# Attention scores of two heads at once on the row halves of the array, in a decoder block on eight cores

## The chip, the cores and the metric

The kernel runs on the 8 cores of one Trainium2 chip. Each core has its own engines: TensorE (PE in the rows, its weight loads PEld), VectorE (DVE), ScalarE (ACT), GpSimd (POOL) and SyncE (SP), which here issues the weight transfers. The cores run the same program on different tokens and exchange nothing. The metric is the device time of one execution, set by the slowest core.

## The reference

One layer of a decoder, cut to what matters (`D` = 1024, feed-forward width 2816, 12 heads of 64 in 3 groups of 4):

```
x = x + 1/2 * (silu(h @ w1_gate) * (h @ w1_up)) @ w1_down        # h = rms(x)
u = rms(x);   q, k, v, z, qm, gates = u @ w_in                   # gates: 3 x 1024, sigmoid
# A: group g of (window, dilation) = (128,1), (512,4), (2048,16), head h of 4
logits = q_gh @ k_gh.T / 8 + bias_gh          # -1e30 where no key
o_g, lse_g = softmax(logits) @ v_gh, logsumexp(logits)
a = sum_g softmax_g(lse_g) * o_g              # the three groups of a head slot merge
# B: trailing means over 2/4/8/16 positions of z, minus z, a linear map per group
# C: attention of qm (4 heads of 128) into 256 memory tokens
x = x + (sum_b sigmoid(gate_b) * (branch_b @ w_ob)) @ w_out
x = x + 1/2 * (silu(h @ w2_gate) * (h @ w2_up)) @ w2_down
y = rms(x)
```

The keys, values and pooling inputs of the tokens are outputs too, and one decode token per core goes through the same layer against its caches ("self" in the names).

## The kernel before

**Work.** A core computes 130 own columns (128 prompt tokens, a spare one and its decode token); the first feed-forward part and the k, v and z projections it computes for up to 704 columns, since neighbours' keys are needed. Weights come as tiles of 128 x 1024 f32 (512 KB), numbered in the order of use, through a ring of 14 slots. SP issues the transfers (L628) when a slot is free.

**Parts.** A tile that multiplies many columns is split. ACT makes the high part (f32 with shortened mantissa, L1047), DVE the low part in bf16 (L1293), and for some tiles ACT the bf16 top of the high part (L1052). The job then runs one f32 pass (L657) and two bf16 passes (L664, L665). A tile that multiplies only the 130 own columns multiplies the f32 values as they are (L976), which the hardware runs as two records for each matmul. The gate jobs of the second feed-forward part (`gate2`) are split: eight f32 matmuls over 260 columns, the high and the low part of `h` side by side (L965), and eight bf16 ones over 130 (L968).

**The list of jobs.** All projections are one list of jobs: mem_k, mem_v, k, q, v, z, qm, gate, pool, branch, out, gate2/up2, down2. Each engine walks through this list in order; nothing is scheduled at run time. `j` is a job's number, `s` the number counted from the first z job. Results rotate over four PSUM banks, and DVE or ACT takes each from its bank before PE may write it again. Splits of later tiles stand between the jobs in each engine's order, at places a planner works out (`FETCH_HIGH`, `FETCH_LOW`); `splits.until` issues them.

**The attention.** Its pieces hang on jobs from `s` = 0 on, by hand-written tables. Head `h` occupies five jobs: `HEAD_SCORES` (0, 5, 10, 15) three matmuls with 64 rows, one for each group, into PSUM banks 4, 5 and 6 (L777). DVE then scales them and adds the bias rows (L1423, four segments), takes the row maximum over 1280 logits (L1427), ACT the exponential (L1172), DVE divides (L1434), PE transposes at `HEAD_TURN` (4, 9, 14, 19) in ten 128x128 pieces (L784), ACT copies them out (L1191), and after two heads `pair_weigh` (11, 21) multiplies by the values of both heads, each on one column half of the array (L799). The decode token's pieces stand at `s` = 1 (scores), 4 (turn, L829) and 7 (weigh, L843 and L846), the memory attention's at 22, 28 and 31. Bias rows come by DMA that POOL issues (L1743) and masks (L1751).

**Around the first k job.** DVE's program has the split of tile K2 and then the reductions and reciprocals: first `small` values, then the reciprocal of the 704 root-mean-squares (L1558). ACT made the roots of `v` ahead of them (L1233). The tile K2 lands in slot `X_SLOT`, `x_full` in the rows.

**The end.** `out` (L995) gives the second residual; its mean square is summed by `own_sum` on DVE (L1519, seven of eight squares) and by two matmuls on PE (L891, L893). The same closes the kernel after `down2`, and `x_own` and `rstd` lead to the output.

Of the kernel before, what the change touches and what calls it, by code (L numbers as in the profile page):

```python
# [31 lines left out]
P = 128  # L32
# [177 lines left out]
HEAD_SCORES = tuple(PACE * h for h in range(HG))  # L210
HEAD_TURN = tuple(PACE * h + 4 for h in range(HG))
PAIR_WEIGH = tuple(PACE * h + 6 for h in range(1, HG, 2))
SELF_SCORES, SELF_TURN, SELF_WEIGH = 1, 4, 7
MEM_SCORES, MEM_TURN, MEM_WEIGH = 22, 28, 31
GATE_AFTER = (FILL + MEM_TURN + 1, FILL + MEM_WEIGH + 1, FIRST["branch"])
# [20 lines left out]
SLOT_FROM = (0,) * RING + (T_K + 2, T_OB + 4, T_GU2 + 8, T_GU2 + 9, T_Z + HEAD_SCORES[3] + 6, T_Z + PAIR_WEIGH[1] + 7,  # L236
# [3 lines left out]
              K_SLOT: FILL + HEAD_SCORES[3], V_SLOT: FILL + PAIR_WEIGH[1], U_SLOTS[0]: FIRST["z"] - 1,  # L240
# [3 lines left out]
def in_parts(t):  # L244

    return t >= T_DOWN2 or t >= T_GU2 and (t - T_GU2) % 2 == 0


def place_tiles():

    slots, before, count, last = [], [], [], [None] * len(SLOT_FROM)
    uses = [0] * len(SLOT_FROM)
    for t in range(NT):
        free = [n for n in range(len(SLOT_FROM)) if SLOT_FROM[n] <= t < SLOT_UNTIL[n]]
        if in_parts(t):
            free.remove(K_SLOT)
# [27 lines left out]
def job_time(job):  # L284

    if job.kind in ("mem_k", "mem_v", "z"):
        return 3.9
    if job.kind == "k":
        return 3.9 * job.at[3] / 384
    if job.kind == "v":  # L290
        return 2.8
    if job.kind == "branch":
        return 0.22 * BRANCH_K[job.at[0]]
    if job.kind == "down2":
        return 4.2
    if job.kind == "gate2":
        return 1.5
    return 0.3 if job.kind == "pool" else 1.8
# [23 lines left out]
def paced(fetch):  # L322


    out = []
    for j, (job, t) in enumerate(zip(JOBS, fetch)):
        if j >= FIRST["gate2"] - 1:
            room = {"out": 0, "gate2": 1, "up2": job.at[0] % 2, "down2": 3}[job.kind]
            n = out[-1]
# [44 lines left out]
def decoder_step(nc, i, o):  # L374
    with ExitStack() as ctx:
# [30 lines left out]
        u_own = sb("u_own", [P, KD, NOWN])  # L406
        ident = sb("ident", [P, P])
# [176 lines left out]
        def _(sp):  # L584
# [18 lines left out]
            for t in range(2, NT):  # L603
                n = SLOT[t]
                if BEFORE[t] is not None:
                    tile_released(sp, BEFORE[t])
                elif n == X_SLOT:
                    sp.wait_ge(u_low, 2 * KD)
                    sp.wait_ge(sem("own_kept"), 1)
                elif n == M_SLOTS[0]:  # L610
                    sp.wait_ge(sem("sm_weighed"), 1)
                elif n == K_SLOT:
                    sp.wait_ge(sem("scored"), HG)
# [23 lines left out]
        def _(pe):  # L637
# [10 lines left out]
            def ready(t):  # L648
                if not is_split(t):
                    pe.wait_ge(w_in[SLOT[t]], 16 * (USES[t] + 1))  # L650
                else:
                    pe.wait_ge(w_split_low, split_count(t))
                    if T_MEMK <= t < T_GU2:
                        pe.wait_ge(w_top, split_count(t) - T_MEMK)
# [112 lines left out]
            def head_scores(h):  # L767
                if h == 0:
# [4 lines left out]
                else:  # L773
                    pe.wait_ge(sem("turned_taken"), 3 * h)
                part = slice(DH * (h % 2), DH * (h % 2) + DH)
                for g in range(NG):
                    last = pe.matmul(ps[:, 4 + g, 0:KEYS[g]], q[part, 2 * g + h // 2, 0:P],  # L777
                                     kt[part, h // 2, KT_AT[g]:KT_AT[g] + KEYS[g]], start=True, stop=True)
                last.then_inc(sem("scored"), 1)

            def head_turn(h):
                pe.wait_ge(sem("normal"), h + 1)
                for n in range(LG_W // P):
# [104 lines left out]
            def own_stat(n, bank):  # L888
# [3 lines left out]
                pe.wait_ge(sem("squared2"), KD * (n + 1))  # L892
                pe.matmul(ps[:, bank, 0:NOWN], mean[:, :], sq2[:, KD - 1, :], start=False, stop=True  # L893
                          ).then_inc(sem("meaned"), 1)

            for j, job in enumerate(JOBS):
# [63 lines left out]
                elif job.kind == "gate2":  # L960
# [66 lines left out]
                if s in HEAD_SCORES:  # L1027
                    head_scores(HEAD_SCORES.index(s))
# [15 lines left out]
        def _(act):  # L1044
# [4 lines left out]
            def top_one(t):  # L1049
                if T_MEMK <= t < T_GU2:  # L1050
# [164 lines left out]
            for j, job in enumerate(JOBS):  # L1215
# [19 lines left out]
                for h in range(HG):  # L1235
                    if s == HEAD_SCORES[h] + 1:
# [51 lines left out]
        def _(dve):  # L1288
# [127 lines left out]
            def head_top(h):  # L1416
                row, raw = logits[:, h % 2, :], bias[:, h % 2, :]
                dve.wait_ge(sem("scored"), h + 1)
                dve.wait_ge(sem("bias_made"), h + 1)
                if h >= 2:  # L1420
                    dve.wait_ge(sem("turned"), 3 * (h - 1))
                for at, keys, _, g in SEGMENTS:
                    dve.scalar_tensor_tensor(row[:, at:at + keys], ps[:, 4 + g, at - LG_AT[g]:at - LG_AT[g] + keys], DH ** -0.5,  # L1423
                                             raw[:, at:at + keys][:, ::-1], ALU.mult, ALU.add)
                at = SEGMENTS[0][0] + SEGMENTS[0][1]
# [90 lines left out]
            def own_sum(n):  # L1516

                dve.wait_ge(sem("squared2"), KD * (n + 1) - 1)
                dve.tensor_reduce(ssum[:, n * NOWN:(n + 1) * NOWN], sq2[:, 0:KD - 1, :].rearrange("p k t -> p t k"), AX_X, ALU.add  # L1519
# [22 lines left out]
            for j, job in enumerate(JOBS):  # L1542
                splits.until(FETCH_LOW[j])
                at, s, bank = job.at, j - FILL, job_bank(j)
                if j == FIRST["mem_k"]:
                    dve.wait_ge(sem("mem_rooted"), 1)
                    dve.reciprocal(mem_rstd, mem_rstd)
                    order.then_wait(dve.reciprocal(mem_col, mem_col))
                if j == FIRST["k"]:
# [8 lines left out]
                    order.then_wait(dve.reciprocal(rstd[:, :], rstd[:, :]))  # L1558
                    dve.wait_ge(sem("own_kept"), 1)
                if FIRST["k"] <= j < FIRST["k"] + 4:  # L1560
                    for k in range(2):
                        own_u(2 * (j - FIRST["k"]) + k)
                dve.wait_ge(job_done, j + 1)
# [35 lines left out]
                elif job.kind == "gate":  # L1599
                    if at[0] == 0:  # L1600
                        dve.wait_ge(sem("ss_turned"), 1)
                    dve.tensor_copy(gates[:, at[0], :], own_src).then_inc(job_taken, 1)
# [16 lines left out]
                elif job.kind == "out":  # L1619
# [4 lines left out]
                    if d == KD - 1:  # L1624
                        u2_low(d)
                        own_sum(0)
                elif job.kind == "down2":
# [6 lines left out]
                    if d == KD - 2:  # L1634
                        own_sum(1)
# [29 lines left out]
                for h in range(HG):  # L1665
                    if s == HEAD_SCORES[h]:
                        head_top(h)
                    if s == HEAD_SCORES[h] + 2:
                        head_normal(h)
                if j == FIRST["v"] - 1:  # L1670
# [27 lines left out]
        def _(gp):  # L1698
# [36 lines left out]
            def head_rows(h):  # L1735
                if h >= 2:
                    gp.wait_ge(sem("topped"), h - 1)
# [3 lines left out]
                for n, (at, keys, _, _) in enumerate(SEGMENTS):  # L1741
                    row = rows_dram[h, ROW_AT[n]:ROW_AT[n] + ROW_LEN[n]]
                    gp.dma_start(bias[:, h % 2, at:at + keys], bass.AP(row.tensor, row.offset, [[1, P], [1, keys]])  # L1743
                                 ).then_inc(sem(f"bias_in{h % 2}"), 16)

            def head_mask(h):
                gp.wait_ge(sem(f"bias_in{h % 2}"), 16 * len(SEGMENTS) * (h // 2 + 1))
                gp.wait_ge(sem("exists_in"), 16)
                for at, keys, _, _ in SEGMENTS:
                    to = bias[:, h % 2, at:at + keys]  # L1750
                    ins = gp.tensor_tensor(to, to, exists[:, at:at + keys], ALU.add)  # L1751
                ins.then_inc(sem("bias_made"), 1)

            def head_bias(h):
                head_rows(h)
                head_mask(h)
# [18 lines left out]
            for h in range(2):  # L1775
                head_rows(h)
            for h in range(2):
                store_v(h)
                head_mask(h)
# [4 lines left out]
            head_bias(2)  # L1784
            head_rows(3)
# [3 lines left out]
            head_mask(3)  # L1789
# [214 lines left out]
```

## Time and profile before

| | us |
|---|---|
| median of 3 runs (lowest to highest) | 858.28 (858.01 to 859.39) |
| the profiled execution | 858.24 |
| its span, slowest core (core 1) | 856.4 |
| spans of cores 0 to 7 | 850.5, 856.4, 850.6, 854.5, 849.1, 854.4, 852.6, 848.7 |
| TensorE busy, core 1 | 839.8 (98% of the span) |

The span goes from the first to the last instruction of a core; 1.84 us of the profiled execution lie outside it. Times in the rows below are us from the span's start.

### The profile page before, as it was taken

The page shows a single profiled execution, that of the slowest core. Times are in us where ns is not written, and L with a number is a line of the kernel's source. Part 1 is how long each engine was busy: PE and PEld are TensorE (multiplying, and loading weights), DVE is VectorE, ACT ScalarE, POOL GpSimd, SP SyncE. Part 2 cuts the span into 40 slices and gives each one's busy share as a digit, 9 for nine tenths or more (in the row PEclk, how much of TensorE's full clock was granted, in tenths as well). Part 3 has the DMA queues.
Part 4 walks back from the last instruction along what each step waited for, and adds up shares of the span by engine and source line. Part 5 has one row for each costly group of instructions (what it writes and reads, how often), then busy time and mean ns, then how long its engine had stood idle before and what let it go on. Part 6 is the DMA issues. An engine that isn't in the chain of part 4 may idle for free.

```text
span 856.4 us, 14409 instructions; the slowest of 8 cores (848.7 to 856.4 us)
## 1 busy us (share of the span) xinstructions
PE 839.8 (98%) x6216; PEld 677.5 (79%) x6216; DVE 494.8 (58%) x767; ACT 305.7 (36%) x454; POOL 69.8 (8%) x100
## 2 busy tenths in 40 slices
PE   8999999999999999999999999899999999999996
PEld 6777777777777777666667678598788899999995
DVE  5966444444344444755766798624633334586787
ACT  5532112121211212333344567333412130765673
POOL 0800000000000000000002000003436100000000
PEclk9999999999999999999999999999999999999998
DMA  8322112222221222222223234659677779899992
GB/s 248 103 75 75 68 56 74 76 75 74 74 69 61 69 74 74 74 74 74 75 70 104 98 99 132 230 184 274 204 205 213 238 229 324 256 312 312 312 312 96
DMA packets 51103, 125.13 MB, mean 146 GB/s; under 512 B 4379, under 2 KB 22955, under 8 KB 50751
## 3 DMA queue, kind: packets, MB, share of 16 engines
q1 hardware_dynamic: 47808, 112.31, 40.9%
q0 software_dynamic: 2944, 11.19, 4.5%
q10 hardware_dynamic: 288, 0.72, 0.4%
q8 instruction: 49, 0.80, 0.4%
q14 instruction: 14, 0.11, 0.0%
HBM read 119.29 MB, written 4.91 MB: 145 GB/s over the span
## 4 chain that ended last, share of the span: by engine, by line
PE 85%; DVE 7%; DMA 3%; ACT 3%; issue 1%; SPq 0%; DVEq 0%; ACTq 0%
PE ps L657 14%; PE ps L664 14%; PE ps L665 13%; PE ps L976 12%; PE ps L739 6%; PE ps L743 6%; PE ps L744 6%; PE ps L965 2%; PE ps L990 2%; PE ps L929 1%; DMA hid_full<-in_w_stream 1%; DMA x_full<-in_w_stream 1%; PE ps L777 1%; DVE w_low_half L1293 1%; PE ps L968 1%; PE ps L942 1%
## 5 line engine op out<-in xcount | busy, mean ns | idle before, releaser
L664 PE MATMUL ps<-u_half,w_low_half 128*128 128x352 bf16 (+4 forms) x768 | 232.4, 315 | 0.6 <-DVE u_half L1314 0.6
L665 PE MATMUL ps<-u_half,w_low_half 128*128 128x352 bf16 (+4 forms) x736 | 220.8, 313 | 0.0
L1293 DVE TENSOR_TENSOR w_low_half<-w_low_full,w_high 128x1024 bf16<-128x1024 f32 x99 | 125.9, 1274 | 64.3 <-ACT w_high L1047 64.3
L657 PE MATMUL ps<-u,w_high 128*128 128x352 f32 (+4 forms) x768 | 151.0, 338 | 4.9 <-ACT w_low_half L1052 2.9
L657 PEld LDWEIGHTS ps<-u,w_high 128*128 128x128 f32 x768 | 124.0, 189 | 11.4 <-DVE hid_full L1573 3.3
L1047 ACT ACTIVATE w_high<-w_low_full 128x1024 fp32r<-128x1024 f32 x99 | 103.4, 1050 | 50.9 <-DMA w_low_full<-in_w_stream 50.6
L664 PEld LDWEIGHTS ps<-u_half,w_low_half 128*128 128x128 bf16 x768 | 75.4, 98 | 48.4 <-issue 2.5
L743 PE MATMUL ps<-u_half,w_low_half 128*128 128x352 bf16 x336 | 104.4, 318 | 0.0
L744 PE MATMUL ps<-u_half,w_low_half 128*128 128x352 bf16 x336 | 102.6, 312 | 0.0
L739 PE MATMUL ps<-u,w_high 128*128 128x352 f32 x336 | 101.2, 382 | 0.0
L665 PEld LDWEIGHTS ps<-u_half,w_low_half 128*128 128x128 bf16 x736 | 72.4, 98 | 33.1 <-issue 0.7
L1125 ACT ACTIVATE act_tmp<-act_tmp 128x704 f32<-128x704 f32 x22 | 17.4, 790 | 216.8 <-DVE act_tmp L1369 210.7
L739 PEld LDWEIGHTS ps<-u,w_high 128*128 128x128 f32 x336 | 57.0, 190 | 8.6
L976 PE MATMUL ps<-u_own,w_low_full 128*128 128x130 f32 x480 | 60.1, 281 | 0.0
L976 PEld LDWEIGHTS ps<-u_own,w_low_full 128*128 128x128 f32 x480 | 57.0, 194 | 1.6 <-issue 1.5
L743 PEld LDWEIGHTS ps<-u_half,w_low_half 128*128 128x128 bf16 x336 | 32.5, 97 | 29.7
L1369 DVE TENSOR_TENSOR act_tmp<-ps,rstd 128x704 f32<-128x704 f32 x20 | 17.8, 891 | 63.4 <-PE ps L665 63.4
L1118 ACT ACTIVATE u<-hid_full 128x704 fp32r<-128x704 f32 x42 | 30.9, 782 | 58.7 <-PE ps L744 55.7
L1298 DVE CAST w_low_half<-w_high 128x1024 bf16<-128x1024 f32 x64 | 50.3, 786 | 2.2
L744 PEld LDWEIGHTS ps<-u_half,w_low_half 128*128 128x128 bf16 x336 | 33.3, 99 | 8.6
L1348 DVE TENSOR_TENSOR u_half<-hid_full,u 128x704 bf16<-128x704 f32 x42 | 38.7, 920 | 0.0
L1375 DVE TENSOR_TENSOR hid_full<-ps,rstd 128x704 f32<-128x704 f32 x20 | 17.7, 885 | 35.2 <-PE ps L665 35.2
(370 smaller groups left out, 1141.4 us busy)
## 6 DMA issues: line engine op xcount, KB each, us to landing
w_low_full<-in_w_stream SPq DMA_DIRECT2D x138, 512.0 KB, 3.9
hid_full<-in_w_stream SPq DMA_DIRECT2D x32, 512.0 KB, 9.9
u_full<-in_w_stream SPq DMA_DIRECT2D x18, 512.0 KB, 9.6
x_full<-in_w_stream SPq DMA_DIRECT2D x14, 512.0 KB, 8.5
gates_full<-in_w_stream SPq DMA_DIRECT2D x5, 512.0 KB, 5.2
x_full<-in_x SPq DMA_DIRECT2D x6, 352.0 KB, 8.9
out_k<-hid_full POOLq DMA_DIRECT2D x1, 1284.0 KB, 5.6
w_low_full<-in_w_stream SPq DMA_DIRECT2D x4, 256.0 KB, 9.0
```

The lines of the kernel that those rows point to most:

```text
L657: pe.matmul(out, w[0], act[:, k, 0, cols], start=first, stop=False)
L664: pe.matmul(out, w[1], act16[:, k, 1, cols], start=False, stop=False)
L665: return pe.matmul(out, w[2], act16[:, k, 0, cols], start=False, stop=last)
L739: pe.matmul(out, weight(t, 4 * e + b // 2)[0], hid_parts(first + e)[0][:, cols], start=n == 0 and e == 0, stop=False)
L743: pe.matmul(out, w[1], parts[:, 1, cols], start=False, stop=False)
L744: last = pe.matmul(out, w[2], parts[:, 0, cols], start=False, stop=n == FT // 2 - 1 and e == 1)
L976: last = pe.matmul(own_out, own_weight(job.tiles[0], k), u_own[:, k, :], start=k == 0, stop=k == KD - 1)
L1047: act.activation(tile_high[SLOT[t]], tile_raw[SLOT[t]], ACT.Copy).then_inc(w_split_high, 1)
L1118: act.activation(hid_parts(e)[0], hid_f[:, f, :], ACT.Copy).then_inc(hs_high, 1)
L1293: low = dve.tensor_tensor(tile_low[SLOT[t]], tile_raw[SLOT[t]], tile_high[SLOT[t]].bitcast(F32), ALU.subtract)
L1298: dve.tensor_copy(tile_high16[SLOT[t]], tile_high[SLOT[t]].bitcast(F32)).then_inc(w_split_low, 1)
L1348: dve.tensor_tensor(pair[:, 0, :], hid_f[:, e % FT, :], part.bitcast(F32), ALU.subtract).then_inc(hs_low, 1)
```

## The change

The three score matmuls of a head become three pairs: at `s` = 0, 1, 2 for heads 0 and 1, and at 10, 11, 12 for heads 2 and 3, group `s` of both heads goes at once, head 0's 64 rows on the lower and head 1's on the upper row half of the array, into two PSUM banks. Everything behind (bias, maximum, exponential, turn, weigh) gets new places, and the bias rows are fetched and masked group by group. Beside this, 11 of the 24 gate jobs are split in parts like `gate2`, for which `u` is kept in parts too (made at `s` = 8 and 9); the reciprocals at the first k job stand ahead of K2's split; `own_sum` adds six squares and stands earlier; slots and fetches of the tiles follow the new places.

```
+PAIR_SCORES = tuple(2 * PACE * c for c in range(HG // 2))
+SCORE_BANKS = ((4, 5), (6, 4), (5, 6))
+HEAD_EXP = tuple(2 * PACE * (h // 2) + 2 + h % 2 for h in range(HG))
+HEAD_NORMAL = tuple(2 * PACE * (h // 2) + 3 + h % 2 for h in range(HG))
+HEAD_TURN = tuple(2 * PACE * (h // 2) + 6 + 2 * (h % 2) for h in range(HG))
+PAIR_WEIGH = tuple(2 * PACE * c + 10 for c in range(HG // 2))
 ...
 def in_parts(t):
+    if T_GATE <= t < T_POOL:
+        return t - T_GATE in (2, 3, 4, 12, 13, 14, 15)
+    if T_POOL < t < T_OB:
+        return (t - T_POOL) % 2 == 1
     return t >= T_DOWN2 or t >= T_GU2 and (t - T_GU2) % 2 == 0
 ...
+            def pair_scores(c, g):
+                if g:
+                    pe.wait_ge(sem("biased"), 2 * NG * c + (1, 3)[g - 1])
+                elif c:
+                    pe.wait_ge(sem("turned_taken"), 6 * c)
...
+                for half in range(2):
+                    part = slice(DH * half, DH * half + DH)
+                    last = pe.matmul(ps[:, SCORE_BANKS[g][half], 0:KEYS[g]], q[part, 2 * g + c, 0:P],
+                                     kt[part, c, KT_AT[g]:KT_AT[g] + KEYS[g]], start=True, stop=True)
                 last.then_inc(sem("scored"), 1)
 ...
+                elif job.kind == "gate" and in_parts(job.tiles[0]):
+                    if at[0] == FIRST_PARTS:
+                        pe.wait_ge(sem("u_own_low"), 1)
+                        pe.wait_ge(sem("u_own_topped"), 1)
+                    both = ps[:, bank, 0:2 * NOWN].rearrange("p (s t) -> p s t", s=2)
+                    for k in range(KD):
+                        pe.matmul(both, weight(job.tiles[0], k)[0], u[:, k, :, OWN], start=k == 0, stop=False)
+                    for k in range(KD):
+                        last = pe.matmul(own_out, weight(job.tiles[0], k)[1], u_own_top[:, k, :], start=False,
+                                         stop=k == KD - 1)
 ...
+                if s == HEAD_TURN[1]:
+                    act.wait_ge(sem("u_own_made"), KD)
+                    act.activation(u[:, :, 0, OWN], u_own[:, :, :], ACT.Copy).then_inc(sem("u_own_high"), 1)
+                    act.activation(u_own_top[:, :, :], u_own[:, :, :], ACT.Copy).then_inc(sem("u_own_topped"), 1)
 ...
+                if s == HEAD_TURN[1] + 1:
+                    dve.wait_ge(sem("u_own_high"), 1)
+                    dve.tensor_tensor(u[:, :, 1, OWN], u_own[:, :, :], u[:, :, 0, OWN].bitcast(F32),
+                                      ALU.subtract).then_inc(sem("u_own_low"), 1)
 ...
             for j, job in enumerate(JOBS):
-                splits.until(FETCH_LOW[j])
...
                 if j == FIRST["k"]:
                     dve.wait_ge(sem("state_in"), 16)
...
                     order.then_wait(dve.reciprocal(rstd[:, :], rstd[:, :]))
+                splits.until(FETCH_LOW[j])
 ...
+                if job.kind in ("out", "down2") and at[0] == KD - 1:
+                    own_sum(("out", "down2").index(job.kind))
```

**DVE at the first k job.** The rows stand in program order; `rstd` is the reciprocal of the 704 roots, `x_half` the low part of tile K2, `u_own` the own columns of `u`. Before:

```order
L1569 TENSOR_SCALAR hid_full<-ps,small 128x256
L1293 TENSOR_TENSOR x_half<-x_full,x 128x1024
L1552 TENSOR_REDUCE small<-state 128x1 x4
L1555 RECIPROCAL small<-small 128x20
L1556 RECIPROCAL small<-small 2x2
L1558 RECIPROCAL rstd<-rstd 128x704
L1507 SCALAR_TENSOR_TENSOR u_own<-x_own,gain,rstd 128x130 x2
```

And now:

```order
L1614 TENSOR_SCALAR hid_full<-ps,small 128x256
L1588 TENSOR_REDUCE small<-state 128x1 x4
L1591 RECIPROCAL small<-small 128x20
L1592 RECIPROCAL small<-small 2x2
L1594 RECIPROCAL rstd<-rstd 128x704
L1329 TENSOR_TENSOR x_half<-x_full,x 128x1024
L1549 SCALAR_TENSOR_TENSOR u_own<-x_own,gain,rstd 128x130 x2
```

The long reciprocal has moved from behind K2's split to ahead of it.

**DVE from the third z job to the first qm job (`s` = 2 to 4).** `hid_full<-ps,x_full` is scores plus bias, `hid_full<-ps,rstd` the take of a z job, `gates_full` holds the decode token's logits, whose turn on PE waits for the last row. Before:

```order
L1594 TENSOR_TENSOR hid_full<-ps,rstd 128x328
L1433 RECIPROCAL small<-small 128x1
L1434 TENSOR_SCALAR hid_full<-hid_full,small 128x1280
L1594 TENSOR_TENSOR hid_full<-ps,rstd 128x328
L1473 RECIPROCAL small<-small 4x1
L1474 TENSOR_SCALAR gates_full<-gates_full,small 4x387
```

And now:

```order
L1461 SCALAR_TENSOR_TENSOR hid_full<-ps,x_full 128x512 x2
L1468 MEMSET hid_full 128x1
L1469 TENSOR_REDUCE small<-hid_full 128x1
L1470 TENSOR_SCALAR small<-small 128x1
L1468 MEMSET hid_full 128x1
L1469 TENSOR_REDUCE small<-hid_full 128x1
L1470 TENSOR_SCALAR small<-small 128x1
L1639 TENSOR_TENSOR hid_full<-ps,rstd 128x328
L1475 RECIPROCAL small<-small 128x1
L1476 TENSOR_SCALAR hid_full<-hid_full,small 128x1280
L1515 RECIPROCAL small<-small 4x1
L1516 TENSOR_SCALAR gates_full<-gates_full,small 4x387
```

The third group's bias and the maxima of two heads now stand between the z jobs, ahead of the decode token's row.

**ACT and DVE around the second turn (`s` = 8 and 9).** On ACT, `u_full<-ps` are copies of transposed weights of head 1, L1079 the high part of a tile. ACT now:

```order
L1223 ACTIVATE u_full<-ps 128x256
L1274 ACTIVATE u<-u_own 128x8x130
L1275 ACTIVATE u_own_top<-u_own 128x1040
L1079 ACTIVATE w_high<-w_low_full 128x1024
L1204 ACTIVATE hid_full,small<-hid_full,small 128x1280 x2
```

and before, with nothing between the copies and the next exponential:

```order
L1191 ACTIVATE u_full<-ps 128x256 x2
L1191 ACTIVATE u_full<-ps 128x128
L1191 ACTIVATE u_full<-ps 128x384
L1191 ACTIVATE u_full<-ps 128x256
L1172 ACTIVATE hid_full,small<-hid_full,small 128x1280
```

On DVE, `gates_full<-ps` takes a gate job's result, and L1720 is the low part of `u_own`. DVE now:

```order
L1650 COPY gates_full<-ps 128x130
L1503 COPY q_spread<-qm 128x4
L1329 TENSOR_TENSOR w_low_half<-w_low_full,w_high 128x1024
L1650 COPY gates_full<-ps 128x130
L1720 TENSOR_TENSOR u<-u_own,u 128x8x130
L1573 TENSOR_REDUCE gates_full<-ps 128x130
```

The split of a gate tile (L1079 on ACT, L1329 on DVE) stands between the parts of `u` on both engines; before, no split stood in this stretch.

## Rows read from the trace of the kernel before

**Rows 1.** Windows, core 1: busy us (instructions) PE to POOL, clock, DMA share, GB/s.

```profile
744.00:840.00 96.00, 95.78 (x957) 93.56 (x956) 74.72 (x141) 62.15 (x117) 0.00 (x0) 1.00 0.99 311
```

**Rows 2.** Timeline, TensorE, core 1, k jobs: start, us, instructions, [idle before].

```profile
545.62 0.33 PE L665 MATMUL ps<-u_half,x_half 128*128 128x386 bf16 x1
548.85 1.79 PE L657 MATMUL ps<-u,w_high 128*128 128x386 f32 x8 [2.91 <-ACT w_low_half L1052]
```

**Rows 3.** Timeline, VectorE, core 1, the same stretch.

```profile
539.21 1.23 DVE L1293 TENSOR_TENSOR x_half<-x_full,x 128x1024 bf16<-128x1024 f32 x1 [4.99 <-ACT x L1047]
...
540.83 4.54 DVE L1558 RECIPROCAL rstd<-rstd 128x704 f32<-128x704 f32 x1
```

**Rows 4.** Timeline, ScalarE, core 1, the same stretch.

```profile
534.74 0.24 ACT L1233 ACTIVATE small<-ps,eps 2x2 f32<-2x2 f32 x1
538.12 1.06 ACT L1047 ACTIVATE x<-x_full 128x1024 fp32r<-128x1024 f32 x1 [3.14 <-DMA x_full<-in_w_stream]
```

**Rows 5.** Timeline, VectorE, core 7, the same place of the program.

```profile
534.39 1.23 DVE L1293 TENSOR_TENSOR x_half<-x_full,x 128x1024 bf16<-128x1024 f32 x1 [2.08 <-ACT x L1047]
```

**Rows 6.** Windows, core 1, behind the k jobs' wait, columns as in rows 1.

```profile
550.00:560.00 10.00, 10.00 (x67) 7.30 (x66) 4.56 (x9) 3.06 (x3) 0.00 (x0) 0.83 0.17 54
```

**Rows 7.** Timeline, TensorE, core 1, a turn, a head's scores, what follows.

```profile
626.71 1.25 PE L784 MATMUL ps<-ident,hid_full 128*128 128x128 f32 x10
...
630.23 2.41 PE L777 MATMUL ps<-hid_full 64*128 64x384 f32 x6
632.57 2.06 PE L976 MATMUL ps<-u_own,x_full 128*128 128x130 f32 x16
634.46 1.95 PE L976 MATMUL ps<-u_own,w_low_full 128*128 128x130 f32 x16
636.25 0.73 PE L843 MATMUL ps<-s_turned,hid_full 128*128 128x2 f32 x6
```

**Rows 8.** Timeline, TensorE, core 1: column halves, and the full array.

```profile
651.78 2.40 PE L799 MATMUL ps<-u_full,hid_full 128*64 128x128 f32 x40
654.11 2.06 PE L976 MATMUL ps<-u_own,w_low_full 128*128 128x130 f32 x16
...
696.08 1.95 PE L876 MATMUL ps<-u_full,hid_full 128*128 128x128 f32 x16
697.87 1.84 PE L883 MATMUL ps<-s_turned,u_full 128*128 128x1 f32 x16
```

**Rows 9.** Timeline, TensorE, core 1: a gate2 job and the up2 jobs around.

```profile
754.99 1.20 PE L965 MATMUL ps<-hid 128*128 128x260 f32 x8
756.03 0.64 PE L968 MATMUL ps<-hid_half 128*128 128x130 bf16 x8
756.51 2.00 PE L976 MATMUL ps<-u_own,hid_full 128*128 128x130 f32 x16
758.27 1.19 PE L965 MATMUL ps<-hid 128*128 128x260 f32 x8
```

**Rows 10.** Timeline, VectorE, core 1, head 0's chain.

```profile
612.71 1.68 DVE L1423 SCALAR_TENSOR_TENSOR hid_full<-ps,x_full 128x192 f32<-128x192 f32 x4 [1.07 <-PE ps L777]
...
614.43 1.49 DVE L1427 TENSOR_REDUCE small<-hid_full 128x1 f32<-128x1280 f32 x1
...
621.68 0.50 DVE L1594 TENSOR_TENSOR hid_full<-ps,rstd 128x328 f32<-128x328 f32 x1 [2.34 <-PE ps L665]
...
622.28 0.89 DVE L1434 TENSOR_SCALAR hid_full<-hid_full,small 128x1280 f32<-128x1280 f32 x1
625.12 0.50 DVE L1594 TENSOR_TENSOR hid_full<-ps,rstd 128x328 f32<-128x328 f32 x1 [1.95 <-PE ps L665]
```

**Rows 11.** Timeline, ScalarE, core 1: copies of a turn; a 128x1040 operation.

```profile
627.34 1.55 ACT L1191 ACTIVATE u_full<-ps 128x384 f32<-128x384 f32 x6 [5.64 <-PE ps L784]
...
707.35 1.07 ACT L1261 ACTIVATE gates_full<-gates_full 128x1040 f32<-128x1040 f32 x1 [12.13 <-DVE gates_full L1602]
```

**Rows 12.** Timeline, VectorE, core 1, the end.

```profile
847.16 1.85 DVE L1519 TENSOR_REDUCE ssum<-x_full 128x130 f32<-128x910 f32 x1 [0.38 <-ACT x_full L1283]
```

More of the change, by code:

```diff
@@ L209 @@
 PACE = 5
-HEAD_SCORES = tuple(PACE * h for h in range(HG))
-HEAD_TURN = tuple(PACE * h + 4 for h in range(HG))
-PAIR_WEIGH = tuple(PACE * h + 6 for h in range(1, HG, 2))
+PAIR_SCORES = tuple(2 * PACE * c for c in range(HG // 2))
[4 more added lines that the diff above has]
+PAIR_WEIGH = tuple(2 * PACE * c + 10 for c in range(HG // 2))
 SELF_SCORES, SELF_TURN, SELF_WEIGH = 1, 4, 7
 MEM_SCORES, MEM_TURN, MEM_WEIGH = 22, 28, 31
+FIRST_PARTS = 2
 GATE_AFTER = (FILL + MEM_TURN + 1, FILL + MEM_WEIGH + 1, FIRST["branch"])
@@ L255, in place_tiles @@
         if in_parts(t):
-            free.remove(K_SLOT)
+            free = [m for m in free if m != K_SLOT]
         n = min(free, key=lambda m: (-1 if last[m] is None else last[m], m))
@@ L295, in job_time @@
         return 4.2
-    if job.kind == "gate2":
+    if job.kind == "gate2" or job.kind == "gate" and in_parts(job.tiles[0]):
         return 1.5
@@ L326, in paced @@
     for j, (job, t) in enumerate(zip(JOBS, fetch)):
-        if j >= FIRST["gate2"] - 1:
+        room = None
+        if job.kind in ("qm", "gate"):
+            room = 1 if j - FILL > HEAD_TURN[-1] or (j - FILL) % (2 * PACE) in (6, 7, 9) else 0
+        elif job.kind == "pool":
+            room = 0
+        elif j >= FIRST["gate2"] - 1:
             room = {"out": 0, "gate2": 1, "up2": job.at[0] % 2, "down2": 3}[job.kind]
+        if room is not None:
             n = out[-1]
@@ L891, in own_stat @@
                 pe.matmul(ps[:, bank, 0:NOWN], mean[:, :], ssum[:, n * NOWN:(n + 1) * NOWN], start=True, stop=False)
-                pe.wait_ge(sem("squared2"), KD * (n + 1))
-                pe.matmul(ps[:, bank, 0:NOWN], mean[:, :], sq2[:, KD - 1, :], start=False, stop=True
-                          ).then_inc(sem("meaned"), 1)
+                for d in (KD - 2, KD - 1):
+                    pe.wait_ge(sem("squared2"), KD * n + d + 1)
+                    last = pe.matmul(ps[:, bank, 0:NOWN], mean[:, :], sq2[:, d, :], start=False, stop=d == KD - 1)
+                last.then_inc(sem("meaned"), 1)
             for j, job in enumerate(JOBS):
@@ L1026, in _ @@
                     pair_weigh(PAIR_WEIGH.index(s))
-                if s in HEAD_SCORES:
-                    head_scores(HEAD_SCORES.index(s))
+                for c in range(HG // 2):
+                    if PAIR_SCORES[c] <= s < PAIR_SCORES[c] + NG:
+                        pair_scores(c, s - PAIR_SCORES[c])
                 if s == SELF_SCORES:
@@ L1413, in _, with head_biased, head_top @@
             splits.until(T_MEMK + 3)
[L1416 to L1419, printed above, removed]
+            def head_biased(h, g):
+                row, raw, bank = logits[:, h % 2, :], bias[:, h % 2, :], SCORE_BANKS[g][h % 2]
+                dve.wait_ge(sem("scored"), NG * (h // 2) + g + 1)
+                dve.wait_ge(sem(f"bias_made{h % 2}"), NG * (h // 2) + g + 1)
                 if h >= 2:
                     dve.wait_ge(sem("turned"), 3 * (h - 1))
[L1422 to L1425, printed above, removed]
+                for at, keys, _, group in SEGMENTS:
+                    if group == g:
+                        last = dve.scalar_tensor_tensor(row[:, at:at + keys], ps[:, bank, at - LG_AT[g]:at - LG_AT[g] + keys],
+                                                        DH ** -0.5, raw[:, at:at + keys][:, ::-1], ALU.mult, ALU.add)
+                last.then_inc(sem("biased"), 1)
+            def head_top(h):
+                row, at = logits[:, h % 2, :], SEGMENTS[0][0] + SEGMENTS[0][1]
+                dve.wait_ge(sem("biased"), NG * (h // 2 + 1) * 2)
                 order.then_wait(dve.memset(row[:, at:at + 1], NEG))
@@ L1558, in _ @@
                     order.then_wait(dve.reciprocal(rstd[:, :], rstd[:, :]))
+                splits.until(FETCH_LOW[j])
+                at, s, bank = job.at, j - FILL, job_bank(j)
+                if j == FIRST["k"]:
                     dve.wait_ge(sem("own_kept"), 1)
+                if j == FIRST["mem_k"]:
+                    dve.wait_ge(sem("mem_rooted"), 1)
+                    dve.reciprocal(mem_rstd, mem_rstd)
+                    order.then_wait(dve.reciprocal(mem_col, mem_col))
                 if FIRST["k"] <= j < FIRST["k"] + 4:
@@ L1601, in _ @@
                         dve.wait_ge(sem("ss_turned"), 1)
-                    dve.tensor_copy(gates[:, at[0], :], own_src).then_inc(job_taken, 1)
+                    if in_parts(job.tiles[0]):
+                        both_parts(gates[:, at[0], :], src).then_inc(job_taken, 1)
+                    else:
+                        dve.tensor_copy(gates[:, at[0], :], own_src).then_inc(job_taken, 1)
                 elif job.kind == "pool":
@@ L1733, in _, with parts_of, head_rows @@
             gp.dma_start(exists, i["exists"].partition_broadcast(P)).then_inc(sem("exists_in"), 16)
-            def head_rows(h):
+            def parts_of(g):
+                return [n for n, segment in enumerate(SEGMENTS) if segment[3] == g]
+            def head_rows(h, g):
                 if h >= 2:
-                    gp.wait_ge(sem("topped"), h - 1)
+                    gp.wait_ge(sem("biased"), 2 * g + h % 2 + 1)
                 else:
@@ L1775, in _ @@
             for h in range(2):
-                head_rows(h)
+                for g in range(NG):
+                    head_rows(h, g)
             for h in range(2):
                 store_v(h)
-                head_mask(h)
+                for g in range(NG):
+                    head_mask(h, g)
             gp.dma_start(inv, i["inv_count"].partition_broadcast(P)).then_inc(sem("inv_in"), 16)
             store_v(2)
-            head_bias(2)
-            head_rows(3)
+            for g in range(NG):
+                for h in (2, 3):
+                    head_rows(h, g)
             gp.wait_ge(sem("v_row_made"), 1)
@@ L1788, in _ @@
                 gp.dma_start(o["v_new"][:, g * GW:(g + 1) * GW], v_new(g)).then_inc(stored, 16)
-            head_mask(3)
+            for g in range(NG):
+                for h in (2, 3):
+                    head_mask(h, g)
             store("z", z, FIRST["qm"])
```

60 lines of the change are left out of this document (25 added, 35 removed).

## The prediction

> **What bounds the kernel now.** The slowest core, core 1, takes 856.4 of 858.24 us, and TensorE is busy for 98% of it, so first come the windows, to see where TensorE waits for something and where the end is set. From 744 us on the transfers are saturated (share 0.99, 311 GB/s) and TensorE is busy throughout [rows 1]: that part streams its weights at the rate of the memory and can't be shortened by this change; but it begins when the job list gets there, so what is saved or lost ahead of it shifts the end one for one.
>
> Ahead of it TensorE has one real wait on core 1, in the timeline of the k jobs: 3.1 us from the last record of K2 (545.62 plus its spacing of 0.16) to 548.85 [rows 2]. VectorE shows why. It splits K2 at 539.21 and then runs the 4.54 us reciprocal ahead of K3's split [rows 3]. Before K2's split it was idle for 4.99 us, since the tile came late: ScalarE began its high part only at 538.12, after a wait for the transfer, though the roots were done at 534.98 [rows 4]. On core 7 the tile came early and the split stood at 534.39 [rows 5]; so the wait belongs to the cores where K2 is late, and these have the long spans. Behind the wait TensorE ran at the lower clock: the window from 550 to 560 has a granted clock of 0.83 [rows 6], that is about a third of 10 us at 1.2 instead of 2.4 GHz, which costs half of it, 1.7 us.
>
> In the attention's stretch TensorE's rows follow each other without a gap [rows 7, 8], so every matmul there is on the path, while VectorE and ScalarE have gaps of 2 to 6 us, and in one place 12 [rows 10, 11].
>
> **The change part by part** (core 1, minus is a gain).
>
> *Reciprocals ahead of K2's split.* They now run in the idle time: from 535.2 (roots at 534.98, then the small ones) plus 4.54, to 539.8; K2's split follows, 0.6 later than its 539.21, or 1.0 with the hand-overs between the small operations. TensorE reached K2 with no slack, so it waits 0.6 to 1.2 there; I take 0.9. K3's split then has nothing long ahead of it: the 3.1 us go, and with them the 1.7 us of low clock. -3.1 + 0.9 - 1.7 = **-3.9** (bounds -4.2, and -1.9 if the new wait brings the low clock too). On cores with an early K2 the split waits for the reciprocal instead and 0.5 to 1 is lost; they have 5.8 us or more to spare (spans near 850).
>
> *Scores in pairs.* A head's three matmuls, six records, occupy 630.23 to 632.57, 2.34 us, and the gate job behind them takes 1.89 instead of the 1.79 of the next one [rows 7]: 2.44 a head, 9.76 for four. At the rate of a full-array f32 matmul (16 records of 128 columns in 697.87 - 696.08 = 1.79 us, 0.87 ns a column [rows 8]) the 2560 columns take 2.24, so at least 0.2 of the 2.44 is for entering and leaving the half-array form. Row halves side by side aren't in the trace. The nearest rows are the column halves of `pair_weigh`: 40 records of 128 columns in 654.11 - 651.78 = 2.33 us, 0.058 a record where the full array needs 0.112 [rows 8], so two halves run at once. I take that for row halves: two pairs of heads at 2.2, and six entries at 0.2 to 0.3 instead of four: 4.4 + 1.5 = 5.9, **-3.8**. Bounds: -4.2, and, with the halves one after the other, +0.7 (four times 2.24 and six entries at 0.25), up to +2.8 if each half enters by itself (twelve entries at 0.3).
>
> The Trainium skill (TensorEngine Tiling (Array Packing), Key Properties) says that changing the tiling mode drains TensorE, which speaks against cutting four events into six. The row has it: 0.2 to 0.3 an event, in the sum at 0.5 for the two more; the rule gives no reason to take more.
>
> *Eleven gate jobs in parts.* A plain gate takes 1.79 [rows 7]. In the second feed-forward part a job in parts and a plain one take together 758.27 - 754.99 = 3.28 [rows 9], against 3.58 for two plain ones: 0.30 a job, times 11 = **-3.3**. Bounds: 1.79 less the part's own 1.52 (756.51 - 754.99), 0.27, -3.0; and -4.4 at 0.4, if runs of parts save the change of form between jobs. The added splits, 1.05 on ScalarE and 1.2 on VectorE a tile, lie in those engines' gaps, except one (below). Without that cover each would cost TensorE up to its own length.
>
> *Third z job, decode token's turn (`s` = 4).* Behind the third pair of scores VectorE has the two heads' third group (2 x 0.67, as 512 of the 1280 columns of 1.68), two maxima (2 x 1.49 and about 0.15 for small operations each), a z job's take (0.50), head 0's division (0.89, a reciprocal of about 0.1 ahead, since 622.28 follows a take that began at 621.68), and only then the decode token's over 387 columns (some 0.5 with its reciprocal, an estimate from the 0.89 for 1280): 6.7 us. TensorE in that time has a z job (3.44, between two takes) and a qm job (1.79): 5.2 [rows 7, 10]. A new wait of **+1.5**; 0.9 to 2.3 as the exponential, which division 0 needs, comes early or late. Before, that row followed the take at 625.12 and was done before the turn of head 0 ended (626.71 + 1.25).
>
> *`u` in parts (`s` = 8 to 10).* From the end of the turn of head 1: ScalarE's copies end 0.9 later (627.34 + 1.55 against 626.71 + 1.25 [rows 7, 11]); then two operations over 1040 columns (2 x 1.05 [rows 11]) and a gate tile's high part (1.05); VectorE splits that tile (1.23 [rows 3]), takes gate 1 (0.3) and makes `u`'s low part (as a split, 1.23). 6.8 us, for which gate 2 waits on TensorE. TensorE has only gate 1 (1.8 to 1.9) in between. A new wait of **+4.9**; queued behind it are pair_weigh and the second pair's scores, the whole path. Lower bound +2.4, if the tile's split were out of the way. After a wait of 2.91 us the low clock came once [rows 2, 6]; after 4.9 I take it again: **+1.7** (0 if not).
>
> *The end.* `own_sum` takes 1.85 for seven squares at 847.16, ahead of the last take [rows 12]. Six take 1.85 x 6/7 = 1.6, and it starts earlier by what the seventh square was late (0.38 of idle): **-0.5** (0 to -0.7). After `out` the same sum now stands ahead of the last `out` take; what it gains on PE's last wait it gives to that take: 0. The new slots and fetch order may bring a tile of the saturated stream one place later, which is 1.7 (512 KB at 311 GB/s [rows 1]); the last `out` job still frees the slots that open it, so I take **+0.3** (0 to 1.7).
>
> Sum: -3.9 - 3.8 - 3.3 + 1.5 + 4.9 + 1.7 - 0.5 + 0.3 = -3.1. Core 1 comes to 853.3. Cores without the late tile have the same without the first term, about +0.8: core 6, at 852.6 in the table with a short wait of its own, comes to about 853, so core 1 or 6 sets the time: 858.24 - 3.1 = **855.1 us**. The profiled execution stands 0.04 under the median of before, so the forecast needs no correction.
>
> **The rivals.**
>
> *The halves take turns (slower).* If the two row halves of a pair run one after the other, the scores cost 0.7 to 2.8 more instead of 3.8 less, and the sum is +1.4 to +3.5: 859.6 to 861.7, in the middle 860.7. Place: the six pairs. It decides at the spacing of a pair's records: 0.16 a record and below is the forecast, 0.32 (a head's 384 columns before) this. For it: each f32 matmul is two records here, and nothing in the trace shows two row halves. Against it: the column halves. The Trainium skill (TensorEngine Tiling (Array Packing), Key Properties) says that different tiles can load and multiply in parallel, which is against it too. With records that overlap in part, halfway: about 857.5.
>
> *The wait for `u` is shorter or leaves the clock alone.* Without the low clock 853.4; with the wait at its lower bound too, 851 to 852, where core 6 sets the time. For it: the low clock is seen after one wait and needn't follow another.
>
> *More low clock.* The 1.5 us wait at `s` = 4 or the 0.9 at K2 bring it too, 1.7 each: 856.8 to 858.5, no change that can be told. For it: behind the tiny matmuls at 636.25 [rows 7], with no wait at all, the clock also fell, so it takes little.
>
> *The parts and pairs don't matter* because the stream sets the end: against it [rows 1], the stream starts when slots come free, and those wait for the jobs.
>
> **How the numbers follow.** Measurements of this kernel can tell about 0.2%, 1.7 us, from no change: faster is below 856.6, slower above 860.0. Chances: the forecast, 854 to 856.5, 0.40; shorter wait or no low clock, 851 to 854, 0.20; more low clock or half overlap, 856.5 to 860, 0.28; halves in turn, above 860, 0.12. Faster 0.60, same 0.28, slower 0.12. The range of 8 in 10 leaves out the outer part of the first and the last: 852.0 to 859.3.
>
> **What would show it.** K: the reciprocal starts near 535.2, TensorE waits about 0.9 before K2 and not before K3, and the clock from 550 to 560 is 1.0. Scores: the two halves of a pair start within a few ns, three groups of about 0.9, 0.9 and 1.1 us at six places. Gates: jobs in parts 1.5 long. New waits of TensorE: the decode token's turn for VectorE's L1516 (1.5), gate 2 for L1720 (4.9), with a low clock behind the latter. End: the last sum 1.6 long. The forecast fails if the pairs' halves take turns, if gate 2 waits 2 us less or more than 4.9, or if more of the short waits bring the low clock.

## The result, and the profile after

The changed kernel takes 867.9 us (median of 5 runs, 863.46 to 883.19) against 858.15 for the kernel before (5 runs, 857.26 to 859.39): a ratio of 1.0097, 95% interval 1.0080 to 1.0113. One of the five, 883.19, is a slow execution in which cores 0 and 1 had a granted clock of 0.96; this ratio, and all times and ratios of the experiments below, leave such executions out, and without it the median is 866.6. The kernel is 1% slower, where 855.1 was forecast and 852.0 to 859.3 given as the range. The profiled execution took 868.41; its slowest core is core 0 with a span of 866.6 (core 1: 859.6).

Where the time went shows on core 0 between its first scores and its first `out` job. In the kernel before (start, duration, instructions):

```profile
605.56 2.41 PE L777 MATMUL ps<-hid_full 64*128 64x384 f32 x6
...
720.07 2.18 PE L995 MATMUL ps<-hid_full,w_low_full 128*128 128x130 f32 x18
```

and in the changed kernel:

```profile
609.30 0.92 PE L795 MATMUL ps<-hid_full 64*128 64x384 f32 x4
610.14 1.47 PE L672 MATMUL ps<-u,gates 128*128 128x328 f32 x8
...
619.96 1.13 PE L795 MATMUL ps<-hid_full 64*128 64x512 f32 x4
621.02 1.47 PE L672 MATMUL ps<-u,w_high 128*128 128x328 f32 x8
624.57 1.95 PE L1007 MATMUL ps<-u_own,u_full 128*128 128x130 f32 x16
632.61 0.47 PE L849 MATMUL ps<-ident,gates_full 4*128 4x4 f32 x3 [6.09 <-DVE gates_full L1516]
...
656.09 2.07 PE L997 MATMUL ps<-u,w_high 128*128 128x260 f32 x8 [4.80 <-DVE u L1720]
...
687.31 1.25 PE L997 MATMUL ps<-u,x 128*128 128x260 f32 x8
688.40 0.64 PE L999 MATMUL ps<-u_own_top,x_half 128*128 128x130 bf16 x8
688.85 1.22 PE L997 MATMUL ps<-u,w_high 128*128 128x260 f32 x8
...
734.60 1.62 PE L1026 MATMUL ps<-hid_full,w_low_full 128*128 128x130 f32 x13
```

The stretch was 114.5 us and is 125.3, 10.8 more. On core 1, the slowest core before, it was 114.5 as well:

```profile
610.26 2.41 PE L777 MATMUL ps<-hid_full 64*128 64x384 f32 x6
...
724.73 3.52 PE L995 MATMUL ps<-hid_full,w_low_full 128*128 128x130 f32 x30
```

So from slowest core to slowest core (856.4 to 866.6) 1.0 us was gained ahead of the scores, 10.8 lost in the stretch and 0.3 lost behind it.

The four records of a pair's first group take 0.84 (610.14 - 609.30), where two halves in turn would take 1.28 for the columns alone at the prediction's 0.32 a record: the halves do run side by side. But TensorE, which did not wait here before, waits 6.1 us for the decode token's row (L1516) and 4.8 for `u`'s low part (L1720), ahead of gate 2, the first gate job in parts.

VectorE and GpSimd show what the first wait is made of. VectorE, core 0, behind the third pair of scores:

```profile
624.32 1.49 DVE L1469 TENSOR_REDUCE small<-hid_full 128x1 f32<-128x1280 f32 x1
...
625.91 0.49 DVE L1639 TENSOR_TENSOR hid_full<-ps,rstd 128x328 f32<-128x328 f32 x1
626.31 0.15 DVE L1475 RECIPROCAL small<-small 128x1 f32<-128x1 f32 x1
626.50 5.54 DVE L1476 TENSOR_SCALAR hid_full<-hid_full,small 128x1280 f32<-128x1280 f32 x1
631.97 0.15 DVE L1515 RECIPROCAL small<-small 4x1 f32<-4x1 f32 x1
632.15 0.41 DVE L1516 TENSOR_SCALAR gates_full<-gates_full,small 4x387 f32<-4x387 f32 x1
632.49 0.27 DVE L1643 COPY qm<-ps 128x130 f32<-128x130 f32 x1
632.69 0.14 DVE L1475 RECIPROCAL small<-small 128x1 f32<-128x1 f32 x1
632.86 0.89 DVE L1476 TENSOR_SCALAR hid_full<-hid_full,small 128x1280 f32<-128x1280 f32 x1
```

GpSimd, core 0, the masks of heads 2 and 3:

```profile
624.76 6.57 POOL L1808 TENSOR_TENSOR x_full<-x_full,act_tmp 128x192 f32<-128x192 f32 x8
631.28 0.88 POOL L1813 DMA_DIRECT2D out_z<-hid_full  x1
```

Head 0's division takes 5.54 us, head 1's, the same operation, 0.89 as before [rows 10]. The long one starts inside GpSimd's eight mask additions and ends 0.7 behind the last of them. The change puts the masks of both heads in one run here. In the kernel before, on core 1, head 2's ran from 625.80 to 629.31, behind head 0's division [rows 10], and head 3's from 644.31.

The clock is the third loss. Windows of core 0 in which TensorE is busy throughout, columns as in [rows 1], before:

```profile
630.00:640.00 10.00, 10.00 (x74) 9.94 (x73) 3.26 (x8) 1.45 (x2) 5.47 (x10) 0.83 0.56 176
```

and after:

```profile
632.61:638.61 6.00, 6.00 (x36) 5.96 (x37) 2.53 (x5) 1.18 (x3) 5.43 (x9) 0.59 0.69 228
644.00:649.00 5.00, 5.00 (x30) 4.98 (x30) 0.37 (x2) 0.12 (x1) 0.61 (x3) 0.66 0.13 51
656.09:662.09 6.00, 6.00 (x51) 5.70 (x53) 0.43 (x1) 0.00 (x0) 0.00 (x0) 0.55 0.27 87
```

The missing share of the clock times the length is what the lower level (1.2 GHz) costs: before 0.17 x 10 = 1.7; after 0.41 x 6 + 0.34 x 5 + 0.45 x 6 = 2.5 + 1.7 + 2.7 = 6.9. The first and the last of these windows begin where the two waits end. The one in the middle lies behind the decode token's tiny matmuls (L863, L866), without any wait, and the 1.7 of the kernel before lies at the same place.

### The profile page after: what moved, and what is told of

Its sections match the earlier page's. It is cut to its first block, busy times and chain, and to the rows that moved or that the text cites. A ratio compares the mean times of both kernels' runs of the same rounds, so it can differ in the third digit from the quotient of the medians.

```text
span 866.6 us, 14465 instructions; the slowest of 8 cores (855.2 to 866.6 us)
## 1 busy us (share of the span) xinstructions
PE 840.0 (97%) x6220; PEld 678.6 (78%) x6220; DVE 515.0 (59%) x779; ACT 317.3 (37%) x467; POOL 70.8 (8%) x100
## 4 chain that ended last, share of the span: by engine, by line
PE 83%; DVE 9%; ACT 4%; DMA 3%; issue 1%; DVEq 0%; SPq 0%; ACTq 0%
PE ps L672 15%; PE ps L679 14%; PE ps L680 14%; PE ps L1007 9%; PE ps L754 6%; PE ps L758 6%; PE ps L759 6%; PE ps L986 2%; DMA w_low_full<-in_w_stream 2%; PE ps L1021 2%; DVE w_low_half L1329 2%; PE ps L950 1%; PE ps L963 1%; PE ps L964 1%; PE ps L989 1%; PE ps L997 1%
## 5 line engine op out<-in xcount | busy, mean ns | idle before, releaser
L1329 DVE TENSOR_TENSOR w_low_half<-w_low_full,w_high 128x1024 bf16<-128x1024 f32 x106 | 136.7, 1292 | 75.8 <-ACT w_high L1079 75.6
L1079 ACT ACTIVATE w_high<-w_low_full 128x1024 fp32r<-128x1024 f32 x106 | 110.7, 1051 | 58.0 <-DMA w_low_full<-in_w_stream 58.0
L1007 PE MATMUL ps<-u_own,w_low_full 128*128 128x130 f32 x384 | 50.0, 288 | 0.0
L1007 PEld LDWEIGHTS ps<-u_own,w_low_full 128*128 128x128 f32 x384 | 47.5, 201 | 0.1
```

Source lines behind the costliest of these rows:

```text
L1007: last = pe.matmul(own_out, own_weight(job.tiles[0], k), u_own[:, k, :], start=k == 0, stop=k == KD - 1)
L1079: act.activation(tile_high[SLOT[t]], tile_raw[SLOT[t]], ACT.Copy).then_inc(w_split_high, 1)
L1329: low = dve.tensor_tensor(tile_low[SLOT[t]], tile_raw[SLOT[t]], tile_high[SLOT[t]].bitcast(F32), ALU.subtract)
```

## The experiments

Two theories of the long division stood against each other: that GpSimd's masks hold it up, and that something beside it does, as the exponential of head 1 that ScalarE runs at the same time (626.25 to 627.6) over the neighbouring logits. Ratios are to the kernel before, run in turn with each kernel on the same chip; their intervals are 95%.

**Masks later.** GpSimd waits until both divisions are done:

```
+            gp.wait_ge(sem("normal"), 2)
             for g in range(NG):
                 for h in (2, 3):
                     head_mask(h, g)
```

> The changed kernel with one wait more on GpSimd: the masks of heads 2 and 3 start only when VectorE has divided heads 0 and 1. Theory (VectorE's division of head 0 is held up by GpSimd's mask additions): the division takes 0.9 us instead of 5.5, TensorE's wait before the decode token's turn falls from 6.1 to about 1.6 us, low clock behind it gets shorter by one phase, and the time falls by 5 to 7 us, to about 861 to 863. Rival (the division is slow for another cause, as the exponential of head 1 beside it on ScalarE): division 5.5 us, wait 6.1 us, time as that of the changed kernel, 865 to 868.

Measured 857.6 us, ratio 1.0007 (0.9994 to 1.0019). By the two ratios (1.0097 and 1.0007) this is 7.7 us below the changed kernel, a little more than expected. VectorE, core 0:

```profile
622.53 0.15 DVE L1475 RECIPROCAL small<-small 128x1 f32<-128x1 f32 x1
622.72 0.89 DVE L1476 TENSOR_SCALAR hid_full<-hid_full,small 128x1280 f32<-128x1280 f32 x1
```

TensorE's waits there (total, times, longest):

```profile
PE ps L997 <- DVE u L1720: 4.4, 1, 4.4
PE ps L849 <- DVE gates_full L1516: 1.4, 1, 1.4
```

The division takes 0.89 with head 1's exponential still beside it: that rival falls. The wait is 1.4, on all eight cores, and no low clock follows it directly on any of them.

**Parts of `u` early.** They are made behind the decode token's turn instead of behind head 1's:

```
-                if s == HEAD_TURN[1]:
+                if s == SELF_TURN:
                     act.wait_ge(sem("u_own_made"), KD)
...
-                if s == HEAD_TURN[1] + 1:
+                if s == SELF_TURN + 1:
                     dve.wait_ge(sem("u_own_high"), 1)
```

> The changed kernel with the parts of u made after the decode token's turn (ScalarE at s = 4, VectorE at s = 5) instead of at s = 8 and 9. Theory (gate 2 waits only for the chain copies, parts of u, tile split, low part): the wait of 4.8 us at gate 2 goes, with one or two low-clock phases, and the time falls by 5 to 8 us, to about 861. Rival (the wait only moves, since gate 2's own tile split on ScalarE and VectorE is as late as u): TensorE waits 3 us or more at gate 2 or 3 for a tile's low part, time 865 or more.

Measured 857.5 us, ratio 1.0001 (0.9988 to 1.0015). The wait at gate 2 is gone and didn't come back at a tile's split. The cores of this run also settle when the masks hold the division. On core 5 the bias rows had landed in time and seven masks ran in one go; the division was held through four of them, until GpSimd had to wait for the last rows:

```profile
620.10 5.35 POOL L1808 TENSOR_TENSOR x_full<-x_full,act_tmp 128x192 f32<-128x192 f32 x7
626.67 1.26 POOL L1808 TENSOR_TENSOR x_full<-x_full,act_tmp 128x512 f32<-128x512 f32 x1 [1.21 <-DMA x_full<-bias_rows]
```

```profile
621.86 4.28 DVE L1476 TENSOR_SCALAR hid_full<-hid_full,small 128x1280 f32<-128x1280 f32 x1
626.07 0.14 DVE L1515 RECIPROCAL small<-small 4x1 f32<-4x1 f32 x1
```

On core 0 the rows came later, GpSimd paused between masks, and the division fell into a pause:

```profile
620.36 1.14 POOL L1808 TENSOR_TENSOR x_full<-x_full,act_tmp 128x192 f32<-128x192 f32 x2
622.64 4.02 POOL L1808 TENSOR_TENSOR x_full<-x_full,act_tmp 128x192 f32<-128x192 f32 x4 [1.14 <-DMA x_full<-bias_rows]
```

```profile
622.12 0.89 DVE L1476 TENSOR_SCALAR hid_full<-hid_full,small 128x1280 f32<-128x1280 f32 x1
```

So whether it is held depends on how the bias rows land. The changed kernel's cores show the same: the division takes 5.5 us on cores 0 to 3, 4.3 on cores 4 and 7, 3.1 on core 5 and, in a pause of GpSimd, 0.89 on core 6; the waits are 6.1, then 4.8 and 5.7, 3.6 and 1.6 (on core 7 the decode token's own row was held too). Since core 0 escaped here, this run's gain isn't that of the second wait alone.

**Both.**

> The changed kernel with both edits: masks of heads 2 and 3 after the divisions, parts of u made at s = 4 and 5. Theory (the two waits and the low clock that follows them are the whole loss): waits of TensorE between the first scores and the branch jobs fall from 11 to about 2 us, low clock in that stretch from 5 to 7 us lost to about 2 to 3, and the time comes to 853 to 857, below the kernel before. Rival (the low clock comes from the half-array forms and their switching, not from the waits): low clock still costs 5 us or more there, and the time is 859 to 861.

Measured 851.2 us, ratio 0.9935 (0.9922 to 0.9947): below both kernels, by more than the intervals. Of the two waits 1.4 us are left on every core, and the clock is full throughout the stretch on cores 0, 3, 5 and 6; the others have one phase of 3.4 us, behind the decode token's tiny matmuls as in the kernel before. The half-array forms are all still there, so the 5 us or more of low clock do not come from them: that rival falls. Spans:

```profile
core 0: 842.5 us, clock 0.998
core 1: 847.8 us, clock 0.994
...
core 7: 848.2 us, clock 0.992
```

**No gates in parts.** The changed kernel with `in_parts` as before and without the parts of `u`.

> The changed kernel without the gate jobs in parts and without the parts of u: all 24 gates multiply f32 as before. Theory: the wait of 4.8 us at gate 2 goes and one or two low-clock phases with it, the gates cost 3.3 us more, the wait of 6 us at the decode token's turn stays; the time falls by 2 to 4 us, to about 864. Rival (gates in parts gain nothing, or the stretch is bound elsewhere): time falls by the whole wait, 6 us or more, to 861 or less.

Measured 859.4 us, ratio 1.0023 (1.0011 to 1.0035): by the ratios 6.3 us below the changed kernel, about twice the expected gain, and as the rival had it. The wait for the decode token's row is still 6.1 on core 0. By this run alone it would seem that gates in parts lose; the next says they don't.

**Masks later, no gates in parts.**

> The changed kernel with the masks of heads 2 and 3 after the divisions and without any gate job in parts (no parts of u): of the change the paired scores, the reciprocals' place and the shorter last sum are left. Theory (pairs are worth 3.8 us, gates in parts 3.3, row halves run side by side): the time is 3 us above the kernel with both repairs (851.2), about 854, with a wait of 1.4 us at the decode token's turn. Rival (gates in parts gain nothing in the end): as that kernel, 851 to 852.

Measured 854.0 us, ratio 0.9958 (0.9942 to 0.9975), against 0.9935 with the gates in parts. The difference, 0.0023, is about 2 us and barely clear of the intervals: what the gates in parts gain once their preparation is off the path.

**Both repairs, reciprocals put back** behind K2's split.

> The kernel with both repairs (masks after the divisions, parts of u early), with the reciprocals put back behind K2's split. Theory (the reciprocal behind the split holds K3's split on cores where K2 is late, and the slowest core is one of these): the wait of 3 us at K3 with low clock behind it comes back on some cores, and the time rises by 2 to 5 us, to 853 to 856. Rival (the slowest core is set by something else): the time stays within 1 us of 851.2.

Measured 852.5 us, ratio 0.9935 (0.9921 to 0.9949), the same ratio as with the reciprocals ahead. The wait at K3 is back, 2.1 us on core 2 and 2.4 on core 4, and no low clock follows it there (granted clock 1.00 from 540 to 560 on both). Core 2 is the slowest of that execution, at 850.9, but core 7, where it is 0.5, stands at 849.9. So the wait makes the slowest core about 1 us longer there, and the ratio, to about 0.2%, doesn't show it: the rival holds.

**Reciprocals alone, on the kernel before.** The same edit as in the diff, nothing else.

> The kernel before with one edit alone: the reductions and reciprocals at the first k job stand ahead of K2's split. Theory (as predicted): no wait at K3 on any core, 0.5 to 1 us at K2, and the slowest core loses its 3 us wait and a low-clock phase: 3 to 4 us less, 853.5 to 855. Rival (which core has a late K2 changes from run to run, and the end is set by the slowest for other causes): less than 1.5 us.

Measured 857.4 us, ratio 0.9988 (0.9976 to 1.0000), 1 us, with an interval that reaches none. No core waits at K3 any more, and the slowest is now core 4 (855.7), where the clock was low elsewhere:

```profile
630.00:640.00 10.00, 10.00 (x69) 9.66 (x69) 4.88 (x11) 1.46 (x2) 3.90 (x7) 0.82 0.64 179
640.00:650.00 10.00, 10.00 (x61) 8.58 (x60) 1.71 (x7) 1.49 (x5) 7.40 (x12) 0.84 0.76 203
740.00:750.00 10.00, 9.10 (x70) 8.79 (x71) 5.59 (x7) 4.70 (x9) 0.00 (x0) 0.83 0.93 292
```

**Both repairs, decode token's turn a job later.**

```
-SELF_SCORES, SELF_TURN, SELF_WEIGH = 1, 4, 7
+SELF_SCORES, SELF_TURN, SELF_WEIGH = 1, 5, 7
```

> The kernel with both repairs, with the decode token's turn one job later (at s = 5 instead of 4; the parts of u follow at s = 5 and 6). Theory (the wait left there, 1.4 us, is VectorE's chain behind the third pair of scores, 6.7 us against a z and a qm job): one qm job more in between, 1.8 us, covers it, the wait is under 0.3 us, and the time falls by 1 to 3 us, to 848 to 850. Rival (the wait only goes to the next piece, the turn of head 0): no gain, 851.

Measured 849.0 us, ratio 0.9898 (0.9883 to 0.9913). TensorE no longer waits for that row on core 0, nor ahead of head 0's turn:

```profile
624.22 1.95 PE L1007 MATMUL ps<-u_own,w_low_full 128*128 128x130 f32 x16
626.11 0.34 PE L849 MATMUL ps<-ident,gates_full 4*128 4x4 f32 x3
626.31 0.21 PE L852 MATMUL ps<-ident,gates_full 4*1 4x4 f32 x3
626.45 2.06 PE L1007 MATMUL ps<-u_own,x_full 128*128 128x130 f32 x16
628.35 1.25 PE L804 MATMUL ps<-ident,hid_full 128*128 128x128 f32 x10
```

This is the fastest version: the paired scores and gates in parts, 1.0% below the kernel before instead of 1.0% above.

## Why the prediction was wrong, point by point

From slowest core to slowest core the sum forecast -3.9 ahead of the scores, +1.0 from there to `out` (-3.8 - 3.3 + 1.5 + 4.9 + 1.7) and -0.2 behind it; measured were -1.0, +10.8 and +0.3.

**The step that failed** is the third z job and the decode token's turn: "head 0's division (0.89 ...)", for a wait of +1.5. The chain and its order were right; 1.4 is what the wait is without the masks. The division was priced from a row in which GpSimd was idle, and the text never asked what GpSimd does at its new place. It cost 5.54, the wait became 6.1, and low clock followed. The kernel before had a sign of it. On core 1 a split that starts in its masks, which end at 606.85, takes 2.28 where the next takes 1.22:

```profile
605.66 2.28 DVE L1293 TENSOR_TENSOR gates_half<-gates_full,gates 128x1024 bf16<-128x1024 f32 x1
```

The division was blocked, not slowed in proportion: it ended 0.7 us behind the last addition, both where it took 5.54 and where it took 4.28. The Trainium skill (SBUF — State Buffer, Who interferes with whom) says that VectorE and GpSimd share a pair of SBUF ports as a lock, that a `tensor_scalar` in its two-port form needs the pair, and that the one that issues second blocks until the other is done. By that rule the wait was foreseeable, and these traces agree with it; they show the division held through five additions in a row, not one.

**Low clock: +1.7 predicted**, after gate 2's wait alone; core 0 shows +5.2 (6.9 against 1.7): 2.5 behind the decode token's wait, where the sum had none, and 2.7 behind gate 2's. The rival "more low clock" named the first place, for a wait of 1.5 and at a price of 1.7. Such a wait brought it once, 3.4 us of it behind 1.6 us on core 6 of the changed kernel; behind the 1.4 us of the runs with later masks none followed directly.

**`u` in parts: +4.9 predicted, 4.8 measured.** Its chain ran as worked out.

**Scores: -3.8 predicted.** The three groups of a pair take 0.84, 0.85 (613.78 to 614.63 on core 0) and 1.06, 2.75 for two heads, against 2 x 2.34 [rows 7]: -3.9 for four heads, less 0.1 for each of two more entries, -3.7. The rival of halves in turn fell. No run has the pairs alone.

**Gates: -3.3 predicted.** A job in parts followed by another takes 688.85 - 687.31 = 1.54 against 1.79, or -2.8 for eleven; with and without them the repaired kernels differ by about 2.

**Reciprocals: -3.9 predicted; not there.** On its own core the mechanism works: no wait at K3 in the changed kernel, and 0.5 at K2 instead of 0.9. But it was taken from the one profiled core with the late tile and carried to the slowest of eight. In the profile after, K2 was early on that same core (its high part begins at 534.11, not 538.12 [rows 4]): which cores get it late changes from one execution to the next, and the maximum is set by whichever core has lost most for any cause. Alone the edit gave 1 us (0 to 2).

One cause is common to the slowest cores. In each of the ten profiled executions, of all kernels here, TensorE of the slowest core waits 1.1 to 2.3 us for ScalarE's `u` (L1081 before, L1113 in the changed kernel) in the first 13 us and then has a granted clock of 0.76 from 10 to 17 us. Here is core 1 before, and then core 4 and, without that wait, core 5 of the run with the reciprocals alone, its slowest and its fastest:

```profile
10.00:17.00 7.00, 6.23 (x30) 3.97 (x31) 6.90 (x14) 5.93 (x10) 0.00 (x0) 0.76 1.02 359
10.00:17.00 7.00, 5.83 (x27) 3.91 (x28) 6.90 (x13) 6.17 (x10) 0.00 (x0) 0.76 1.03 367
10.00:17.00 7.00, 6.88 (x45) 4.66 (x44) 6.89 (x13) 5.71 (x8) 0.00 (x0) 1.00 1.04 334
```

The prediction put the long spans down to the late K2 alone; the change leaves this early loss as it was. No run here takes it away, so what it is worth stays open.

**The end: -0.5 predicted.** The last sum takes 1.57, as worked out (1.6). Its effect, and the one tile of +0.3, were not separated.

On core 0, from the first scores to `out`: waits 6.1 + 4.8 and 1.5 in two short ones (L1011, L882), low clock +5.2, scores -3.7, gates -2.8, sum +11.1 against 10.8 measured.

## What to carry to other kernels

When an edit moves work in time, price every moved or neighbouring VectorE operation together with what GpSimd runs at the new place, not only from a row where it ran alone. A wait placed on TensorE's path can cost more than its length: behind those of 4.8 and 6.1 us here low clock cost 2.7 and 2.5 on top, behind those of 1.4 nothing. So put preparation where its engine is idle long before it is needed. A gain read from one core of eight counts only if that core is the slowest in every execution.

## What the runs showed of the hardware that had not been expected

A VectorE division of 128x1280 f32 that takes 0.89 us alone took 5.54 behind five GpSimd additions without a pause between them, 4.28 behind four, and 0.89 where GpSimd paused. VectorE's maximum over the same row (L1469) took its 1.49 us with the additions beside it. The lower level of the clock (1.2 GHz) cost 1.7 us behind the decode token's tiny matmuls, with no wait ahead of it, and 2.5 behind the wait of 6.1 us; no low clock followed the K3 waits of 2.1 and 2.4 us, where one did follow that of 2.91 us in the kernel before [rows 2, 6].
